# Every second weight load issued from ScalarE's DMA queue

### Which function is being tuned?

```
hn = rms_norm(h)                                  # d_model 2048
b, c, xc, q, k, v = split(hn @ w_in)              # 2048 x 4608
yc = b * conv3(c * xc)                            # gated short convolution, 1024 wide
ao = sliding_window_attention(rope(q), rope(k), v, sinks)   # window 128, 16 heads, 4 kv heads
h  = h + concat(rms_norm(yc), rms_norm(ao)) @ w_out         # 2048 x 2048
hn = rms_norm(h)
h  = h + (silu(hn @ w_gate) * (hn @ w_up)) @ w_down         # d_ff 5632
y  = rms_norm(h)
```

### Which lines change?

Odd units from 7 on that are not loaded in parts (7, 9, ... 173; 84 units) are no longer issued by SyncE. ScalarE issues unit m = n + 5 right after `hi(n)`, behind the same two waits (`lo(m - 6)` by VectorE and by GpSimd), and ahead of the other work that it has at n. Buffers, sizes and all arithmetic stay.

```diff
+def by_act(n):
+
+    return n >= RAW and n % 2 == 1 and n not in FINE
@@ SyncE's loop over units
+                if by_act(n):
+                    continue
                 if n >= RAW:
                     sp.wait_ge(s.lo_made, lo_parts(n - RAW))
                     sp.wait_ge(s.lo_pool, n - RAW + 1)
@@ ScalarE's loop over units
                 hi(n)
+                m = n + RAW - 1
+                if m < U_END and by_act(m):
+                    act.wait_ge(s.lo_made, lo_parts(m - RAW))
+                    act.wait_ge(s.lo_pool, m - RAW + 1)
+                    act.dma_start(raw[:, m % RAW, :], unit_src(m)).then_inc(s.raw_in[m % RAW], 16)
                 if n == 7:
```

### What did one profiled run look like?

The page is one execution under the profiler, slowest core; times in us unless marked ns, Lnnn a source line. Parts: engine busy times, 40 slices in busy tenths (PEclk is TensorE's granted clock), DMA queues, the critical chain, the costliest instruction groups (busy, mean ns, idle before and its releaser), DMA issues.

```text
span 628.8 us, 8046 instructions; the slowest of 8 cores (623.4 to 628.8 us)
## 1 busy us (share of the span) xinstructions
PE 560.6 (89%) x2450; PEld 323.3 (51%) x2450; DVE 446.4 (71%) x361; ACT 403.0 (64%) x358; POOL 490.2 (78%) x219
## 2 busy tenths in 40 slices
PE   3988898799899998999998899988999999998893
PEld 2654564466466554555554455555554555554452
DVE  3999769979779865666666666566666566666981
ACT  4655678667588856666666666666666666666772
POOL 2865784967797787888888888888889888988760
PEclk9989999999899999999999999999999999999988
DMA  8999999999789999999999999999999999999961
GB/s 222 323 335 304 336 328 339 304 301 280 260 270 339 339 326 343 342 339 339 339 335 343 339 344 329 347 336 341 337 336 348 328 344 337 342 339 324 280 218 34
DMA packets 33044, 197.92 MB, mean 315 GB/s; under 512 B 4012, under 2 KB 4678, under 8 KB 10596
## 3 DMA queue, kind: packets, MB, share of 16 engines
q1 hardware_dynamic: 32408, 195.93, 94.3%
q0 software_dynamic: 368, 1.23, 0.6%
q10 hardware_dynamic: 226, 0.24, 0.1%
HBM read 196.17 MB, written 1.21 MB: 314 GB/s over the span
## 4 chain that ended last, share of the span: by engine, by line
DMA 49%; POOL 13%; PE 12%; ACT 10%; DVE 6%; issue 5%; SPq 3%; ACTq 0%; DVEq 0%; POOLq 0%
DMA raw<-w_ff_in 31%; DMA raw<-w_down_in 13%; POOL w_lo L1127 12%; ACT w_hi L636 8%; DMA raw<-w_in_in 5%; PE bank L417 4%; PE bank L418 4%; PE bank L419 4%; DVE w_lo L853 3%; SPq L384 2%; DVE mo_lo L871 1%; POOL taps L1141 1%; DVE rot L882 1%; DVE w_lo L848 1%; SPq L376 1%
## 5 line engine op out<-in xcount | busy, mean ns | idle before, releaser
L1127 POOL TENSOR_TENSOR w_lo<-raw,w_hi 128x384 fp32r<-128x384 f32 (+1 forms) x184 | 459.1, 2504 | 118.1 <-ACT w_hi L636 100.4
L853 DVE TENSOR_TENSOR w_lo<-raw,w_hi 128x1664 fp32r<-128x1664 f32 x174 | 343.6, 1984 | 153.5 <-ACT w_hi L636 152.2
L636 ACT ACTIVATE w_hi<-raw 128x2048 fp32r<-128x2048 f32 x174 | 332.6, 1916 | 172.5 <-DMA raw<-w_ff_in 94.1
L417 PE MATMUL bank<-w_hi,hn_hi 128*67 128x512 f32 x352 | 139.4, 396 | 9.8 <-DVE w_lo L853 9.5
L418 PE MATMUL bank<-w_lo,hn_hi 128*67 128x512 f32 x352 | 138.5, 394 | 0.0
L419 PE MATMUL bank<-w_hi,hn_lo 128*67 128x512 f32 x352 | 138.1, 392 | 0.0
L417 PE MATMUL bank<-w_hi,x_hi 128*67 128x512 f32 (+1 forms) x160 | 66.4, 415 | 22.5 <-DVE w_lo L853 11.8
L417 PE MATMUL bank<-w_hi,f_hi 128*67 128x512 f32 x176 | 70.6, 401 | 10.8 <-DVE w_lo L853 6.7
L417 PEld LDWEIGHTS bank<-w_hi,hn_hi 128*67 128x67 f32 x352 | 48.3, 137 | 53.4 <-issue 24.2
L418 PE MATMUL bank<-w_lo,f_hi 128*67 128x512 f32 x176 | 69.9, 397 | 0.0
L419 PE MATMUL bank<-w_hi,f_lo 128*67 128x512 f32 x176 | 69.6, 396 | 0.0
(11 more groups left out here) (147 smaller groups left out, 339.5 us busy)
## 6 DMA issues: line engine op xcount, KB each, us to landing
raw<-w_ff_in SPq DMA_DIRECT2D x88, 1024.0 KB, 13.7
raw<-w_in_in SPq DMA_DIRECT2D x35, 1024.0 KB, 14.1
raw<-w_down_in SPq DMA_DIRECT2D x35, 1024.0 KB, 13.8
raw<-w_out_in SPq DMA_DIRECT2D x16, 1024.0 KB, 7.7
raw<-w_down_in SPq DMA_DIRECT2D x36, 256.0 KB, 11.7
x_t<-x_t_in SPq DMA_DIRECT2D x4, 390.0 KB, 10.4
raw<-w_in_in SPq DMA_DIRECT2D x4, 256.0 KB, 7.8
g_fin<-g_fin_in POOLq DMA_DIRECT2D x1, 536.0 KB, 10.6
```

Source lines behind the costliest of these rows:

```text
L417: mm(out, hi, w[0], start=first and k == 0, stop=False)
L636: act.activation(w_hi[:, n % SPLIT, :], raw[:, n % RAW, :], ACT.Copy).then_inc(s.hi_made, 1)
L853: dve.tensor_tensor(w_lo[:, n % SPLIT, 0:N_DVE], raw[:, n % RAW, 0:N_DVE], w_hi[:, n % SPLIT, 0:N_DVE].bitcast(F32), ALU.subtract).then_in ...
L1127: pool.tensor_tensor(w_lo[:, n % SPLIT, cols], raw[:, n % RAW, cols], w_hi[:, n % SPLIT, cols].bitcast(F32), ALU.subtract).then_inc(s.lo_p ...
```

### How fast was the old version?

| | |
|---|---|
| time, median of 3 runs | 632.73 us (632.55 to 634.13) |
| profiled execution, span of its slowest core (core 1) | 628.8 us |
| spans of the 8 cores in it | 623.4 to 628.8 us |
| busy share of TensorE / GpSimd / VectorE / ScalarE | 89% / 78% / 71% / 64% |
| moved by DMA | 197.92 MB, mean 315 GB/s |
| share of the SyncE queue (q1) in the DMA engines' time | 94.3% |

### Faster or slower?

Change in run time: +1.6%.

The changed kernel takes 644.61 us (median of four runs, 644.4 to 646.68) against 633.43 us for the kernel before in the same comparison: a ratio of 1.0159, 95% interval 1.0126 to 1.0192, so about 10 us (8 to 12 us) slower. The profiled execution took 646.68 us; its slowest core (core 7) spans 645.1 us, and the eight cores span 637.7 to 645.1 us. In some executions the cores of one die run at a lower clock and the kernel takes some per cent longer: the medians given here are over all executions of a kernel, the ratios leave such executions out.

The account below looks back on a forecast made before the run. The prediction took the DMA engines to bound the kernel from 300 to 500 us, at 3.1 us per 1 MB unit. One lost transfer of up to 3.1 us plus shorter stops gave 632.7 + 3.3 = 636.0 us, range 630.5 to 642.0.

Parts of the forecast that it names:

- The price: Around 140 to 190 us: unit 45's load leaves about 8 us later, the queue runs dry, up to 3.1 us lost.
- What the change can touch: DMA idle time around 140 to 190 us, made up nowhere later; the sum lost is about 3 us.
- The two queues share the same engines: From 300 to 500 us: odd units leave well under a microsecond later; with four units waiting neither queue runs empty.
- The saturated stretch: From 300 to 500 us, DMA engines always busy at 339 GB/s, 3.1 us per unit: expected unchanged.
- The other side: Over the saturated 400 us, two queues fill gaps: 1% or 4 us faster, 630 us or below; faster had 0.18.

### Why was the prediction wrong?

It forecast 636.0 us, range 630.5 to 642.0, against 644.61 us: a third of the loss. The direction was right by luck, since the price that it was built on came to nothing. (A unit is a load of 1 MB; `hi(n)` is ScalarE's rounding of unit n, `lo(n)` the remainder that VectorE and GpSimd make of it; the lag at unit n is how much later `hi(n)` ends than in the kernel before.)

- *The price: ScalarE, stopped in its program order around 155 to 166 us, issues unit 45 about 8 us after its buffer is free, the DMA queue runs dry, and one transfer, 3.1 us, is lost.* **This step failed.** In the changed kernel unit 45 leaves at 170.0 us (median of the cores), and on every core at most 1.3 us after both parts of `lo(39)` are made, which frees its buffer. The prediction let the load leave at the end of `hi(40)`; in the trace the issue stands ahead of it (171.60 against 173.40 us for its start, core 7). In the kernel before SyncE issued it at 161.5 us, when GpSimd's part of `lo(39)` was done, and not at 158 us. With all loads on one queue, unit 45 issued at 164.6 us and ScalarE's waits kept, the kernel took 631.6 us, a ratio of 0.999 (0.995 to 1.003): it lags by 5.0 us at unit 47 and by nothing at unit 70, about 256 us.
- *What the change can touch is the DMA engines' idle time, and that is made up nowhere later.* This held, and the size was wrong. From 20 to 255 us the engines' idle time grew from about 8 to 19 us, by 11 us instead of 3.1 us, and from 255 to 560 us they were always busy, before and after. In the other kernels it goes with the loss too: about 9 us idle with one queue and late issues (ratio 0.999), 12 us with 16-byte loads issued by ScalarE (1.0050), 16 us with the second queue on units 7 to 51 (1.0123).
- *The two queues share the same engines, and with four units waiting neither runs empty, so a load's delay is well under a microsecond.* **This was the omission that mattered.** It counted only whether the engines stay busy in the later stretch, not in which order the units land, and left out the start. The second queue gets half of the rate at once, for a unit that stands behind four others: units 3 to 6 start over 19.2 us instead of 12.0 us on one core, `hi(6)` ends 6.8 us late, and the attention scores start at 96.9 us instead of 91.0 (94.8 us with the second queue on units 7 to 51 alone, whose clock there was higher). With the second queue on units 7 to 51 alone the ratio was 1.0123 (1.0073 to 1.0173); on units 21 to 51 alone 1.0116 (1.0085 to 1.0147).
- *ScalarE's issue was priced at nothing.* One takes 0.34 us in the order of an engine that others wait for. With 16-byte loads issued at the same places for units 7 to 51 and all weights on one queue the ratio was 1.0050 (1.0017 to 1.0082), about 3 us of 632.
- *The saturated stretch stays unchanged.* This held as far as the runs can tell: with the second queue from unit 69 on alone, 1.0041 (0.9982 to 1.0100). Up to 1% isn't excluded.
- *The other side, that two queues fill gaps and move the bytes faster,* didn't happen: 338 and 330 GB/s from 300 to 500 us on the slowest core, against 339.

The main cause of the measured 1.6%: units land out of turn when a second queue takes half of the rate ahead of older units. TensorE falls behind, buffers come free late, and the DMA engines stand idle for some 11 us more before 255 us. Units 7 to 51 on the second queue cost 1.23%; ScalarE's issues at the same places cost 0.50% of that, which leaves about 0.7%, some 4.6 us, for the second queue itself. These two come from different chips, and their intervals overlap a little (1.0073 and 1.0082). The cores with a mean clock of 0.965 or more separate them better: they span 8.5 us more than such cores of the kernel before on the same chip with the second queue, and 3.3 us more with the 16-byte loads. How far each single wait between 100 and 195 us carries the lag is read from the traces only, and no run kept both queues with the units in order.

The rest, up to 2.6 us, stays open. It needn't lie in the saturated stretch: the changed kernel and the one with the second queue on units 7 to 51 run the same instructions up to unit 48, yet at unit 47 the one lags by 14.9 us and the other by 13.0 us. The changed one had the lower clock from 60 to 95 us (0.88 against 0.96, medians of the cores); that the clock did it is not shown.

The clock misled: TensorE at 0.81 without a pause is the most visible row after the change. Where the DMA engines are always busy it costs little. With all loads on one queue two cores were at 0.81 for about 150 us of it and spanned 625.3 and 624.3 us, among the other six at 619.2 to 630.0 us. A TensorE held back by three units on one queue made that up at clock 1.00 and cost nothing (632.65 us). A kernel with the second queue from unit 1 on kept its lag at clock 1.00 (13.2 us at unit 70, 12.8 us at unit 166). In the changed kernel the lag grows from 10.4 us at unit 70 to 12.6 us at unit 166, so the low clock can have cost about 2 us there.

### What carries over to other kernels?

Where one DMA queue already keeps the engines busy, a second one added no rate here; it let later loads pass earlier ones. Ask of such a change what stands in the first queue at the moment when the second opens, and who needs it first. An issue on an engine that others wait for costs its own time, and a shift of some tenths of a microsecond there can turn the order of two instructions on other engines. Where the DMA engines are busy without a break to the end, measure a change by the idle time that it gives them ahead of that: here 11 us more, and about as much in the time.

### What did the runs show of the hardware?

- Loads on a second queue took half of the rate from the first unit on: 172 GB/s on the first queue and 156 GB/s on the second from 24 to 28 us (core 7), and the first queue's units 3 to 6 started over 19.2 us instead of 12.0 us.
- ScalarE's DMA issue doesn't wait for the end of the activation ahead of it in the program: the one behind `hi(2)` left at 20.46 us, while `hi(2)` ran from 20.14 to 22.06 us.
- `lo(39)` on VectorE took 1.93 us when it started 0.12 us before GpSimd's store, 2.45 us at 0.64 us before it, and 4.18 us when it started 0.14 us after it.
- The granted clock of TensorE can be 0.81 with no pause in its work (the changed kernel, 300 to 500 us) and 1.00 with no pause (the kernel in which TensorE was held back once, 350 to 375 us); in the kernel with the second queue on units 7 to 51, core 0 was at 0.81 from 225 us on and came back to 1.00 by 400 us, while cores 2 to 7 were at 1.00 from 250 to 400 us.
